# The causal mask as 65 extra rows of the segment matmul, in place of a second matmul with the identity

**Profile.** One profiled execution on the slowest core, in us unless ns is written; L12 is line 12 of the kernel. 1 busy time (PEld: TensorE's weight loads), 2 busy tenths in 40 slices (PEclk: granted clock), 3 DMA queues, 4 the chain that ended last, 5 costly groups with the idle time before them and its releaser, 6 DMA issues.

```text
span 1110.4 us, 21222 instructions; the slowest of 8 cores (1103.4 to 1110.4 us)
## 1 busy us (share of the span) xinstructions
PE 1032.1 (93%) x6728; PEld 536.0 (48%) x6728; DVE 693.5 (62%) x1225; ACT 498.9 (45%) x851; POOL 478.0 (43%) x428
## 2 busy tenths in 40 slices
PE   1389999999999999989999999999999999999993
PEld 1134444444554545534444456555555555554561
DVE  0176956578888888864899664454445444445674
ACT  1175877667777777741433552013101310123454
POOL 2151211057776767754367640444444440012432
PEclk9998999999999999989999999999999999999996
DMA  9995443436555754368872184466565532200113
GB/s 147 243 223 93 126 111 97 112 78 108 110 103 120 143 93 83 78 153 252 224 224 71 20 136 91 99 115 131 118 128 119 123 87 39 39 4 1 77 77 151
DMA packets 94106, 126.23 MB, mean 114 GB/s; under 512 B 9952, under 2 KB 71520, under 8 KB 92336
## 3 DMA queue, kind: packets, MB, share of 16 engines
q0 software_dynamic: 18288, 49.52, 27.3%
q1 hardware_dynamic: 75712, 75.37, 23.6%
HBM read 143.62 MB, written 31.03 MB: 157 GB/s over the span
## 4 chain that ended last, share of the span: by engine, by line
PE 81%; DMA 6%; issue 4%; DVE 4%; ACT 3%; POOL 1%; ACTq 0%; DVEq 0%; SPq 0%; POOLq 0%
PE PS L36 73%; DVE s_W L1097 3%; DMA s_RG<-w_xbc 2%; PE PS L507 2%; PE PS L506 2%; DMA s_YS<-x 2%; DMA s_RG<-w_ada 2%; ACT s_W L720 1%; PE PS L681 1%; PE PS L461 1%; ACT s_U L720 1%; PE PS L458 1%; PE PS L516 1%; DMA s_RG<-w_out 1%; PE PS L523 1%
## 5 line engine op out<-in xcount | busy, mean ns | idle before, releaser
L36 PE MATMUL PS<-s_U,s_RG 128*128 128x512 bf16 (+1 forms) x1424 | 272.7, 338 | 5.8 <-DVE s_U L1094 3.3
L720 ACT ACTIVATE s_W<-PS 128x512 f32<-128x512 f32 (+5 forms) x288 | 165.3, 613 | 168.0 <-PE PS L36 124.1
L1538 POOL TENSOR_TENSOR s_W<-s_W 128x512 bf16<-128x512 f32 (+2 forms) x112 | 164.4, 1486 | 103.5 <-ACT s_W L720 93.0
L36 PE MATMUL PS<-s_YC,s_U 128*128 128x512 bf16 (+3 forms) x911 | 190.9, 346 | 4.0 <-ACT s_W L720 4.0
L1097 DVE SCALAR_TENSOR_TENSOR s_W<-PS,s_mod,s_W 128x512 f32<-128x512 f32 (+3 forms) x192 | 124.9, 659 | 110.2 <-PE PS L36 101.0
L1097 DVE SCALAR_TENSOR_TENSOR s_W<-s_W,s_vecs 128x1024 f32<-128x1024 f32 (+1 forms) x136 | 147.5, 1088 | 51.3 <-ACT s_W L720 42.4
L36 PEld LDWEIGHTS PS<-s_U,s_RG 128*128 128x128 bf16 x1424 | 115.5, 98 | 128.5 <-issue 10.2
L36 PE MATMUL PS<-s_YS,s_U 128*128 128x512 bf16 (+3 forms) x872 | 154.3, 332 | 1.9 <-DVE s_YS L1089 1.9
L720 ACT ACTIVATE s_BC<-PS 128x512 f32<-128x512 f32 (+3 forms) x81 | 41.3, 510 | 228.9 <-PE PS L36 223.7
L36 PE MATMUL PS<-s_YS,s_RG 128*128 128x512 bf16 (+3 forms) x792 | 139.0, 332 | 0.0
L1089 DVE TENSOR_TENSOR s_W<-PS,s_W 128x512 f32<-128x512 f32 (+1 forms) x161 | 103.5, 683 | 41.8 <-PE PS L36 34.9
(11 more groups left out here) (190 smaller groups left out, 1153.9 us busy)
## 6 DMA issues: line engine op xcount, KB each, us to landing
s_RG<-w_ada POOLq DMA_DIRECT2D x24, 512.0 KB, 10.3
s_W<-x SPq DMA_DIRECT2D x5, 2048.0 KB, 13.8
zd<-s_W SPq DMA_DIRECT2D x32, 256.0 KB, 2.3
s_W<-zd SPq DMA_DIRECT2D x32, 256.0 KB, 6.3
s_RG<-w_cv POOLq DMA_DIRECT2D x24, 256.0 KB, 10.3
s_YS<-sts SPq DMA_DIRECT2D x12, 512.0 KB, 6.2
yT<-s_W SPq DMA_DIRECT2D x3, 2048.0 KB, 6.3
s_RG<-sts SPq DMA_DIRECT2D x11, 512.0 KB, 7.6
```

The lines of the kernel that those rows point to most:

```text
L36: last = pe.matmul(out, lhsT=l, rhs=m, start=(i == 0), stop=(i == len(pairs) - 1))
L720: A = lambda out, in_, func=AF.Copy, **kw: act.activation(out=out, in_=in_, func=func, **kw)
L1538: return pool.tensor_tensor(out=out, in0=in0, in1=in1, op=op)
```

**Timings so far.**

- time, median of 3: 1113.82 us (1113.48 to 1114.96)
- profiled execution: 1112.03 us, span 1110.4 us on the slowest core
- spans of the 8 cores: 1103.4 to 1110.4 us
- busy share of the span: PE 93%, DVE 62%, ACT 45%, POOL 43%
- the chain that ended last: PE 81%, DMA 6%, issue 4%, DVE 4%, ACT 3%
- L506 and L507 (the two matmuls of `seg`), each: 64 matmuls, 215 to 481 us

**Reference program.**

```python
acs = jnp.cumsum(dta, axis=-1)
causal = jnp.tril(jnp.ones((cl, cl), dtype=bool))
seg = acs[..., :, None] - acs[..., None, :]
lmat = jnp.exp(jnp.where(causal, seg, -jnp.inf))
cb = jnp.einsum('bcsgn,bctgn->bcgst', cm, bm)
y_diag = jnp.einsum('bcgest,bctgep->bcsgep', cb[:, :, :, None] * lmat, xdt)
```

**Change tried.** The mask is written as a sum of products. The 128 positions of a chunk are read in base 3, and for each digit and each block of positions that share the higher digits one row pair holds powers of two, such that the product is about 0 for an allowed pair and at most -2^51 for a masked one. That gives 65 rows, which stand as constants under the 51 rows of both operands; the one matmul then runs over 116 rows. The rows are loaded once in the setup, on GpSimd's DMA queue, for both buffers of each operand. The mask matmul, the tile `maskb`, its copy on ScalarE and its columns of the constants go.

```diff
-C_ID, C_MLE, C_ONES, C_BONES, C_MASK, C_SEL = 0, 128, 256, 384, 512, 640
-NC_ = 656
+C_ID, C_MLE, C_ONES, C_BONES, C_SEL, C_ML, C_MR = 0, 128, 256, 384, 512, 528, 656
+NC_ = 784
+
+
+def stairs():
+    rows = []
+    unit = 1
+    while unit < 128:
+        for b in range(-(-128 // (3 * unit))):
+            a, r = np.zeros(128, np.float32), np.zeros(128, np.float32)
+            seen = set()
+            for i in range(3 * unit * b, min(3 * unit * (b + 1), 128)):
+                digit = (i // unit) % 3
+                seen.add(digit)
+                a[i] = (0.0, -2.0 ** STAIR_LO, -2.0 ** STAIR_HI)[digit]
+                r[i] = (2.0 ** STAIR_HI, 2.0 ** STAIR_LO, 0.0)[digit]
+            if len(seen) > 1:
+                rows.append((a, r))
+        unit *= 3
+    return rows
+
+
+NST = len(stairs())
+SEGK = 51 + NST
...
-                        pe.wait_ge(d_segc, 64)
+                        pe.wait_ge(d_segc, 128)
...
-                pe.matmul(pb[1], lhsT=segL[c % 2][0:51, :], rhs=segR[q // 2][0:51, (q % 2) * 512:(q % 2 + 1) * 512], start=True, stop=False)
-                pe.matmul(pb[1].rearrange("p (h s) -> p h s", s=128), lhsT=identb[:], rhs=bc(maskb[:].unsqueeze(1), [128, 4, 128]), start=False, stop=True).then_inc(p_sg, 1)
+                pe.matmul(pb[1], lhsT=segL[c % 2][0:SEGK, :], rhs=segR[q // 2][0:SEGK, (q % 2) * 512:(q % 2 + 1) * 512], start=True, stop=True).then_inc(p_sg, 1)
...
-            A(maskb[:], cstage[:, 128:256]).then_inc(c_act, 1)
...
                     for g in range(2):
                         load(segR[g][0:48, :], segc_d[g], d_segc)
+                        load(segR[g][51:SEGK, :].rearrange("p (h t) -> p h t", t=128), bc(cst_d[0:NST, C_MR:C_MR + 128].unsqueeze(1), [NST, 8, 128]), d_segc)
...
                     for i in range(2):
                         load(segL[i][48:51, :], cst_d[0:3, C_ONES:C_ONES + 128], d_segc)
+                        load(segL[i][51:SEGK, :], cst_d[0:NST, C_ML:C_ML + 128], d_segc)
```

More of the change, by code:

```diff
@@ L18 @@
 RMS_EPS = 1e-5
-MASKED = -1e30
+STAIR_LO, STAIR_HI = -12, 63
 V_BADA, V_CW, V_CNW, V_SCW, V_SCB = 0, 48, 72, 80, 128
@@ L98, in build_program @@
         onesb = sb("onesb", [128, 128], BF16)
-        maskb = sb("maskb", [128, 128], BF16)
         selb = sb("selb", [128, NS], BF16)
@@ L196, in build_program @@
         csb3 = r3(csb[:, :], 48)
-        cstage = wf(16400, 272)
+        cstage = wf(16400, 144)
         cTf = r3(wf(16912, 136), 17)
@@ L382, in pe_program @@
                     pe.wait_ge(v_cs, 12)
-                    pe.wait_ge(c_act, 6)
+                    pe.wait_ge(c_act, 5)
                     pe.wait_ge(v_dt, 2)
@@ L726, in act_program @@
             A(bonesb[:], cstage[:, 0:128]).then_inc(c_act, 1)
-            A(maskb[:], cstage[:, 128:256]).then_inc(c_act, 1)
-            A(selb[:], cstage[:, 256:272]).then_inc(c_act, 1)
+            A(selb[:], cstage[:, 128:144]).then_inc(c_act, 1)
             A(onesb[:], ones).then_inc(c_act, 1)
@@ L1170, in dve_program @@
                     dve.wait_ge(a_dt, 6)
-                    dve.wait_ge(c_act, 8)
+                    dve.wait_ge(c_act, 7)
                     stt(dt_b, dt_a, 0.0, dt_b, ALU.max, ALU.add).then_inc(v_dt, 1)
@@ L1759, in sp_program @@
             go(cst[:], cst_d[:, 0:384], d_cst)
-            go(cstage, cst_d[:, 384:656], d_cst)
+            go(cstage, cst_d[:, 384:528], d_cst)
             sp.wait_ge(d_w[4], 16)
@@ L1977 @@
     consts[:, C_BONES:C_BONES + 128] = ((idx[:, None] // 64) == (idx[None, :] // 64))
-    consts[:, C_MASK:C_MASK + 128] = np.where(idx[:, None] > idx[None, :], MASKED, 0.0)
+    for i, (a, r) in enumerate(stairs()):
+        consts[i, C_ML:C_ML + 128] = a
+        consts[i, C_MR:C_MR + 128] = r
     for s in range(3):
```

**Predicted.** The prediction took TensorE to bound the loop: 27 us saved over 64 segments, about 20 to 22 us kept after VectorE and ScalarE waits, up to 1 us given to setup loads, hence 1093 us, range 1085 to 1101.

**After the run.** Change in run time: +0.84%.

The changed kernel takes 1123.43 us (median) against 1113.82 us before: slower, ratio 1.0084, 95% interval 1.007 to 1.0098. The forecast was 1093 us, between 1085 and 1101. One timing further down, that of the kernel with the segment matmul issued twice, was disturbed in its timed rounds, and is given by its two undisturbed executions beside the three undisturbed ones of the kernel before in the same series.

A forecast was written before the change was run, and what follows sets the result against it.

The forecast's parts named there:

- TensorE bounds the loop before: In both stretches of the old loop TensorE is busy the whole window (118.0 of 118.0, 130.0 of 130.0 us).
- A segment costs TensorE 0.64 us before and 0.22 us after, 27 us in all: In the loop's 64 segments, one matmul goes and the other's weight load hides: 0.42 us each, 27 us.
- VectorE goes from 84% to about 93% busy and opens only some waits, so that 20 to 22 us stay: In the loop, chunks of about 16.5 us shorten by up to 1.7; some VectorE and ScalarE waits open, keeping 20 to 22.
- A gain in any case, if a smaller one: Whole kernel: faster by over 0.2% at chance 0.95; even without the hidden weight load, 20.5 us off TensorE's segments.
- The way to the other side: Setup mask loads delay GpSimd and weights beyond the loop's gain, VectorE taking most: about 1117 us; slower at 0.02.
- The stall for the output weights behind the loop stays: Behind the loop, output weights load on events of the loop's end, so that wait remains; no size given.

**Why the prediction was wrong.**

The main cause is that VectorE's instructions whose tensors all lie in SBUF and GpSimd's products take turns: where they meet, one of them waits for the other. (These are, on VectorE, the convolution's taps, the normalised product and the state product; on GpSimd the decay of the state, the weighings of the exponentials with C·B, and the gates.) Once TensorE got faster, VectorE ran nearly without idle time, came to these instructions while a product of GpSimd was under way, and needed 144.0 us for them in 248 us of the loop in place of 100.4. At the durations that they have alone (0.75 and 1.22 us), the same instructions would take about 78 and 83 us: the meetings cost VectorE some 18 us before, which its idle time covered, and some 66 us after. VectorE, busy 97 to 99%, became the limit. With GpSimd's products cut to a small part, and nothing else altered, the changed kernel took 1089.0 us and the old one 1112.0 us.

In the loop of 16 chunks the price has two parts. It took 266.6 us before, 275.3 us after, and 240.3 us after with GpSimd's products cut. Of the 35.0 us between the last two, 15.2 went when eight weight loads, which GpSimd issues, were moved to the end of their chunk (260.1 us); the other 19.8 stayed as long as GpSimd's products were whole. So the turns took most of the gain, and the place of these loads made a loss of it.

- **TensorE bounds the loop before: right.** It was busy 118.0 of 118.0 us. With the old pace put back by an extra 51-row matmul in each segment, the changed kernel took 1114.9 us, as before (ratio 1.0008).
- **A segment costs TensorE 0.64 us before and 0.22 us after, 27 us in all: right.** In the changed kernel the 116-row matmul starts at 451.91 us and its successor at 452.13, and its weight load stands behind no idle time. Where nothing else bound the loop, with GpSimd's products cut, the loop took 240.3 us; the old kernel's takes 266.6 us, with or without that cut, so 26.3 us went.
- **VectorE goes from 84% to about 93% busy and opens only some waits, so that 20 to 22 us stay: wrong, and this is the step that failed.** It took the durations of VectorE's instructions as fixed and only shortened the chunk under them. They are not fixed. A tap of the convolution or a 512-element normalised product takes 0.75 us alone, and the 1024-element state product 1.22 us; beside GpSimd the state product took 2.56 us. TensorE's idle time in 248 us of the loop, nearly all of it waits for VectorE and ScalarE, came to 25.8 us, where the forecast had allowed 5 to 7 in the whole kernel. The trace of the kernel before had the sign of it: there the state product already had a mean of 1.43 us against a usual 1.22, and the normalised product 1.07 against 0.74. Added up alone for one chunk, four taps (3.0 us), two normalised products (1.5) and the state product (1.2) of VectorE and four weighings, two gates (1.27 us each) and the decay (1.90) of GpSimd make 5.7 + 9.5 = 15.2 us of turns, as much as the 15.0 us that TensorE needs after the change. By this estimate there was no room for the whole gain; that the sum is the floor of a chunk was not shown.
- **A gain in any case, if a smaller one: wrong, the second half of the miss.** With turns alone the chunks take 16.7 us, against 16.6 and 17.3 us in turn before, a small gain. Chunks 2 to 9 took 18.0 and 19.2 us, because GpSimd issues one weight load more in them, 0.55 us long, ahead of its third weighing, which pushed the fourth weighing and the gate behind it onto VectorE's taps. With these eight loads moved to the chunk's end, the changed kernel took 1106.7 us (ratio 0.995), 15 to 17 us less than without. The old kernel had the same loads in the same place, and its chunks 2 to 9 were no longer than the others; its VectorE was idle 16% of the time.
- **The way to the other side was seen as costly mask loads in the setup: wrong.** With them in place and TensorE's old pace, nothing was lost (1114.9 us).
- **The stall for the output weights behind the loop stays: wrong, but small.** In the changed kernel the longer loop hides the 3.6 us, but at the same place TensorE waits 3.8 us for VectorE, whose last state product took 3.85 us beside GpSimd, so nothing is won. Where the loop was shortened, the stall was back, 3.6 us with GpSimd's products cut and 4.5 us with VectorE's halved.

That the order of the two engines' starts matters, but is not to be cured by a single wait, came from another run: with the decay held back behind the state product, that product fell to 1.22 us, but the taps took 81.1 us in place of 63.8, and the time stayed (1122.4 us). Halving VectorE's own SBUF instructions instead, with GpSimd's work whole, brought 1093.4 us; so VectorE's time, with the turns in it, is what counts. The chain over GpSimd's results is not the limit: in 248 us of the changed loop VectorE's waits come to 2.8 us, and no engine shows a wait for GpSimd's results.

The Trainium skill, "SBUF — State Buffer", section "Who interferes with whom", states that a VectorE instruction with two SBUF inputs contends with a GpSimd instruction that reads SBUF, and that the order of issue decides who blocks. The traces agree: the state product that started 0.43 us behind the decay (1.90 us) ended 1.09 us after the decay's end, about its own 1.22 us, and VectorE's instructions with an operand in PSUM kept their 0.68 us. One tap of the convolution does not fit the order of starts: it started 0.45 us ahead of a product of GpSimd, and yet took 3.54 us. By that rule alone, read ahead of the change, a doubled state product would have been among the rivals.

What stays open: why that tap waited for two products of GpSimd in a row (it ran from 331.55 us to 0.57 us after the second one's end), where waiting for one would have ended it about 1.2 us earlier; and what sets the gap between the 15.2 us of turns and the 16.7 us that a chunk takes.

**What to carry to other kernels.**

Ahead of taking work from the engine that sets the pace, add up, for the next engine, durations as they are alone and as they can get beside the others; for VectorE and GpSimd put the instructions that read and write SBUF alone into one sum, as an estimate, and hold it against the new pace. A group whose mean lies above its shortest instances (1.43 against 1.22 us here) already shows the meeting. And a faster leader can be worth less than a slower one: 0.43 us a segment gave 1099.6 us, 0.22 us gave 1123.4 us, so the order of starts on the engines behind it has to be set anew after such a change, the issues of loads on GpSimd among them.

**What was not expected of the hardware.**

- A matmul over 51 rows between others over 128 costs more than the 0.22 us of its neighbours: it and its successor each took 0.32 us, with 0.42 and 0.23 us of idle time ahead of their weight loads. With a 116-row matmul as the successor these were the same, 25.0 and 13.3 us in 59 segments; the 116-row matmul without a 51-row one ahead of it showed no such idle time and took 0.22 us. Why 51 rows cost this is open.
- Two engines in turns can hold a slow order: once GpSimd's decay had come first, in chunk 1 of the changed kernel, VectorE's state product took 2.56 us or more in every chunk to the end. With the segment matmul issued twice the kernel fell into this in chunk 11, from 404 us on. In the old kernel the same chunk was disturbed as well (2.90 us), and the next was back at 1.22.
